# Transposed norm tiles of a piece's last group: copied inside SBUF instead of through DRAM

### Which function is being tuned?

```python
for l in range(2):                                   # D_MODEL 1024, D_FF 4096
    h = rmsnorm(x, norm1_g[l])
    z = h @ w_in[l]                                  # 1024 x 2304, split among three mixers
    y = concat([gmlp(z), conv31(z), conv3(z)])       # u * (tril(W_s) v + b); GLU, conv, norm, silu; gated conv
    x = x + y @ w_out[l]
    h = rmsnorm(x, norm2_g[l])
    x = x + square(relu(h @ w_ff1[l])) @ w_ff2[l]    # the feed-forward
y = rmsnorm(x, norm_f_g)
```

### Which lines change?

Groups 0, 2, 5, 8, 11, 14 and 17 are the last of a piece. Their `h2s` is no longer stored to `hd`: one DMA copies it from SBUF to its place in `h2T`. It waits for the eviction and for the f1 units of the piece before, and it counts on the semaphore of the piece's last part. The tiles of a piece's earlier groups still go through `hd`, and are all loaded as soon as the f1 units of the piece before are done. The next writers of `uv` wait for the copy where there is one. Besides, the second layer's `norm2_g` row is loaded into `gb[1]` in iteration 9, behind the copy of group 8, and no longer at the start of iteration 10.

```diff
+def early_tiles(k, j):
+    t0, n = groups1(k)[j]
+    cut = tile0(last_group(k)) - FT0[k]
+    return t0, min(t0 + n, cut) - t0
...
+        def h2s_read(eng, m):
+            k = ending(m)
+            if k is None:
+                eng.wait_ge(S.hds, 16 * kept(m))
+            else:
+                j = len(groups1(k)) - 1
+                eng.wait_ge(S.h2l[j], 16 * h2_loads(k, j))
...
             def load_h2(k, j):
-                t0, n = groups1(k)[j]
+                t0, n = early_tiles(k, j)
+                if n <= 0:
+                    return
+                sp.wait_ge(S.p_f1, b1(k))
+                sp.wait_ge(S.hds, 16 * kept(group_of(FLY[k], FT0[k] + t0 + n - 1)))
+                sp.dma_start(out=h2T[:, t0:t0 + n, :, :]..., in_=hd[FLY[k]][...]...).then_inc(S.h2l[j], 16)
+
+            def copy_h2(k):
+                m = last_group(k)
+                t0, n = tile0(m) - FT0[k], nt(m)
                 if k > 0:
                     sp.wait_ge(S.p_f1, b1(k))
-                sp.wait_ge(S.hds, 16 * (group_of(FLY[k], FT0[k] + t0 + n - 1) + 1))
-                sp.dma_start(out=h2T[...], in_=hd[FLY[k]][...]).then_inc(S.h2l[j], 16)
+                sp.wait_ge(S.a_nv, NC(qn2(m) + 1))
+                sp.dma_start(out=h2T[:, t0:t0 + n, :, :]..., in_=h2s[:, 0:n, :, :]...).then_inc(S.h2l[len(groups1(k)) - 1], 16)
...
-                    if kind == 1 and b == NBLK - 1 and i == n1u(k) - 1 and k + 1 < NK and len(groups1(k + 1)) > 1:
-                        load_h2(k + 1, 0)
+                    if kind == 1 and b == NBLK - 1 and i == n1u(k) - 1 and k + 1 < NK:
+                        for j in range(len(groups1(k + 1))):
+                            load_h2(k + 1, j)
...
             def second_norm(m):
-                store_h(m)
-                k = ending(m)
-                if k is not None:
-                    if k == 0 or len(groups1(k)) == 1:
-                        load_h2(k, 0)
-                    if len(groups1(k)) > 1:
-                        load_h2(k, 1)
+                if ending(m) is None:
+                    store_h(m)
+                else:
+                    copy_h2(ending(m))
...
-                if m == 10:
-                    sp.wait_ge(S.d_xn, NC(qn2(8) + 1))
-                    load_gb(1, 1)
...
                     second_norm(m - 1)
+                if m == 9:
+                    sp.wait_ge(S.d_xn, NC(qn2(8) + 1))
+                    load_gb(1, 1)
...
-                    act.wait_ge(S.hds, 16 * m)
+                    h2s_read(act, m - 1)
...
-                            dve.wait_ge(S.hds, 16 * m)
+                            h2s_read(dve, m - 1)
```

More of the change, by code:

```diff
@@ L164, in ending, with h2_loads, kept @@
     return None
+def early_tiles(k, j):
+    t0, n = groups1(k)[j]
+    cut = tile0(last_group(k)) - FT0[k]
+    return t0, min(t0 + n, cut) - t0
+def h2_loads(k, j):
+    c = 0
+    for i in range(k + 1):
+        ng = len(groups1(i))
+        if ng > j:
+            c += (1 if early_tiles(i, j)[1] > 0 else 0) + (1 if j == ng - 1 else 0)
+    return c
+def kept(m):
+    return sum(1 for i in range(m + 1) if ending(i) is None)
 def finals(k, t):
@@ L509, in load_h2 @@
             def load_h2(k, j):
-                t0, n = groups1(k)[j]
+                t0, n = early_tiles(k, j)
[3 more added lines that the diff above has]
+                sp.wait_ge(S.hds, 16 * kept(group_of(FLY[k], FT0[k] + t0 + n - 1)))
+                sp.dma_start(out=h2T[:, t0:t0 + n, :, :].rearrange("p t c n -> p t (c n)"),
+                             in_=hd[FLY[k]][FT0[k] + t0:FT0[k] + t0 + n].rearrange("t p f -> p t f")).then_inc(S.h2l[j], 16)
+            def copy_h2(k):
+                m = last_group(k)
+                t0, n = tile0(m) - FT0[k], nt(m)
                 if k > 0:
                     sp.wait_ge(S.p_f1, b1(k))
-                sp.wait_ge(S.hds, 16 * (group_of(FLY[k], FT0[k] + t0 + n - 1) + 1))
+                sp.wait_ge(S.a_nv, NC(qn2(m) + 1))
                 sp.dma_start(out=h2T[:, t0:t0 + n, :, :].rearrange("p t c n -> p t (c n)"),
-                             in_=hd[FLY[k]][FT0[k] + t0:FT0[k] + t0 + n].rearrange("t p f -> p t f")).then_inc(S.h2l[j], 16)
+                             in_=h2s[:, 0:n, :, :].rearrange("p t c n -> p t (c n)")).then_inc(S.h2l[len(groups1(k)) - 1], 16)
             def load_gb(l, i):
@@ L907, in f1 @@
                 if b == 0 and uh == 0 and hc == 0:
-                    pe.wait_ge(S.h2l[j], 16 * sum(1 for x in range(k + 1) if len(groups1(x)) > j))
+                    pe.wait_ge(S.h2l[j], 16 * h2_loads(k, j))
                 if u >= 2:
```

### What does the profiler show before the change?

How to read it: one execution, slowest core, us unless ns; L and a number is a source line. 1 busy time by engine, 2 the same in 40 slices (tenths; PEclk the granted TensorE clock), 3 DMA queues, 4 the chain that set the end, 5 groups by cost and what they waited for, 6 DMA issues and landing times.

```text
span 1625.6 us, 29679 instructions; the slowest of 8 cores (1602.2 to 1625.6 us)
## 1 busy us (share of the span) xinstructions
PE 1460.5 (90%) x9434; PEld 885.5 (54%) x9434; DVE 977.5 (60%) x2124; ACT 629.5 (39%) x1298; POOL 285.7 (18%) x432
## 2 busy tenths in 40 slices
PE   5558876998899999899899999999998999998997
PEld 4426654666555555456556556556555455544554
DVE  3884775777774655666576565677476563642213
ACT  2224433344334424434335335335245244344333
POOL 5202211111211121311111111111112111112111
PEclk8779998999999999999999999999999999999999
DMA  9987999766679748999855589555468756669982
GB/s 169 181 183 102 184 138 211 146 104 138 101 177 190 141 72 144 171 194 236 163 79 123 81 168 229 123 79 121 76 147 217 129 93 83 119 116 231 144 116 83
DMA packets 172121, 231.72 MB, mean 143 GB/s; under 512 B 7262, under 2 KB 141634, under 8 KB 171970
## 3 DMA queue, kind: packets, MB, share of 16 engines
q0 software_dynamic: 135232, 131.09, 58.3%
q1 hardware_dynamic: 36738, 98.73, 19.0%
HBM read 313.87 MB, written 46.99 MB: 222 GB/s over the span
## 4 chain that ended last, share of the span: by engine, by line
PE 69%; DVE 10%; DMA 8%; issue 8%; ACT 3%; POOL 1%; DVEq 0%; ACTq 0%; SPq 0%; POOLq 0%
PE ps L916 24%; PE ps L931 23%; PE ps L667 10%; PE ps L848 7%; DMA hd<-uv 4%; DVE xn L1265 3%; PE ps L711 2%; DVE acc L1252 2%; DMA h2T<-hd 2%; DMA Win<-w_in 1%; PE ps L763 1%; DMA gb<-norm_g 1%; DVE XF L1452 1%; ACT L1093 1%; DVE ps L1400 1%
## 5 line engine op out<-in xcount | busy, mean ns | idle before, releaser
L916 PE MATMUL ps<-h2T,W 128*128 128x384 bf16 (+1 forms) x3328 | 516.6, 311 | 35.9 <-DMA h2T<-hd 25.6
L931 PE MATMUL ps<-W,aT 128*128 128x512 bf16 x2176 | 498.8, 383 | 27.1 <-DVE XF L1452 25.9
L916 PEld LDWEIGHTS ps<-h2T,W 128*128 128x128 bf16 x3328 | 326.8, 100 | 195.9 <-issue 51.0
L1252 DVE SCALAR_TENSOR_TENSOR acc<-G,cA,acc 128x256 f32<-128x256 f32 x960 | 399.9, 477 | 0.7 <-issue 0.3
L1452 DVE TENSOR_TENSOR XF<-ps,XF 128x512 f32<-128x512 f32 x272 | 187.2, 689 | 311.7 <-PE ps L931 311.4
L931 PEld LDWEIGHTS ps<-W,aT 128*128 128x128 bf16 x2176 | 212.1, 99 | 271.8 <-issue 42.7
L1140 ACT ACTIVATE rlt<-ps 128x384 bf16<-128x384 f32 (+1 forms) x416 | 186.8, 450 | 384.7 <-PE ps L916 383.1
L1559 POOL DMA_DIRECT2D W<-w_ff x224 | 170.3, 764 | 834.3 <-PE ps L931 449.9
L667 PE MATMUL ps<-hT,Win 128*128 128x256 bf16 (+1 forms) x2016 | 236.4, 272 | 10.3 <-DMA Win<-w_in 5.4
L667 PEld LDWEIGHTS ps<-hT,Win 128*128 128x128 bf16 x2016 | 191.9, 100 | 52.9 <-issue 15.5
L1155 ACT ACTIVATE aT<-rlt 128x384 bf16<-128x384 bf16 (+1 forms) x416 | 194.9, 475 | 0.0
(11 more groups left out here) (119 smaller groups left out, 701.2 us busy)
## 6 DMA issues: line engine op xcount, KB each, us to landing
W<-w_ff POOLq DMA_DIRECT2D x224, 512.0 KB, 9.8
XF<-xm SPq DMA_DIRECT2D x34, 512.0 KB, 12.0
xm<-XM SPq DMA_DIRECT2D x16, 1024.0 KB, 5.1
xf<-XF SPq DMA_DIRECT2D x17, 512.0 KB, 15.1
y<-XF SPq DMA_DIRECT2D x17, 512.0 KB, 4.4
XM<-xin SPq DMA_DIRECT2D x8, 1024.0 KB, 10.3
hd<-uv SPq DMA_DIRECT2D x16, 512.0 KB, 10.5
XM<-xf SPq DMA_DIRECT2D x8, 1024.0 KB, 11.3
```

The lines of the kernel that those rows point to most:

```text
L916: ins = pe.matmul(ps[u % 2][:, 0:n], lhsT=W[uh][:, c, hc % 4 * 128:(hc % 4 + 1) * 128], rhs=h2T[:, t0:t0 + n_t, c, :], start=(c == 0), sto ...
L931: ins = pe.matmul(ps[2 + u % 2][:], lhsT=aT[:, c, t * 128:(t + 1) * 128], rhs=W[2 + half][:, c, :], start=(c == 0), stop=(c == 7))
L1252: ins = dve.scalar_tensor_tensor(out=dst, in0=src, scalar=bcw(l, k, c), in1=dst, op0=ALU.mult, op1=ALU.add)
```

### How fast was the old version?

| what | value |
|---|---|
| time, median of 3 runs | 1624.57 us (1619.6 to 1624.67) |
| profiled execution | 1627.2 us, span of its slowest core 1625.6 us |
| spans of the 8 cores | 1602.2 to 1625.6 us |
| TensorE matmul (PE) busy | 1460.5 us, 90% of the span |
| VectorE / ScalarE / GpSimd busy | 60% / 39% / 18% |
| mean granted TensorE clock, core 0 | 0.963 |
| 18 stores of `h2s` to `hd`, issue to landing | 3.8 / 10.5 / 19.6 us (min / median / max) |
| 13 loads of `h2T` from `hd` | 3.7 / 10.6 / 13.4 us |
| 4 loads of the weight rows `gb` | 7.7 / 9.5 / 15.8 us |

### What was predicted before the run?

TensorE, busy 90% of the span, bounds the kernel, so only its gaps can be won: 20 us from four gaps, some 3 us from slow matmuls, about 4 us lost again, giving 1606 us, range 1597 to 1618 us.

### What happened to the run time?

Change in run time: -0.82%.

The changed kernel took 1607.87 us (median of 5 runs, 1604.04 to 1613.64) beside 1624.57 us: a ratio of 0.9918, 95% interval [0.9888, 0.9947]. In the two profiled executions the mean of the 8 cores' spans was 1617.0 us before and 1597.8 us after. Disturbed runs are left out of the ratios and of the means of spans, though not of the medians: without them the kernel before took 1622.1 us in the median, and 14.2 us were won instead of 16.7.

What follows compares the result with a forecast made beforehand.

Steps and rivals of the forecast that it cites:

- the four gaps: TensorE's idle times: three feed-forward waits for transposed-norm loads, 25.6 us together, and 5.4 us for iteration 10's norm weight row.
- the other four pieces: Pieces whose transposed-norm loads land in time before the feed-forward; nothing gained for them.
- Second piece: Piece 1, TensorE's 12.5 us gap: load expected to land around 266 instead of 273.4 us, taking 7 us.
- First and last piece: Piece 0: copy as long as store, only the load goes, 4 us; end of mixers: load leaves path, about 3.5 us.
- The slow matmuls behind a gap: Matmuls following TensorE's shorter gaps: a few slow ones spared, some 3 us.
- The norm row: Iteration 10, TensorE idle before the transposes: weight row loaded an iteration early gives all of its 5.4 us.
- What was given back: About 4 us lost again to VectorE, which used the gaps to run ahead, and to the spread of cores.
- The feared loss: Copies landing late at seven places: ScalarE, then TensorE lose 2 us each or more; near 1632 us; slower overall: 0.05.

### Why was the prediction right, and where it was not?

The prediction was 1606 us in a range of 1597 to 1618; measured were 1607.87 us. The direction and the size were right, but that the number came so close is partly luck: two of the four gaps were judged wrongly, one too low by 1 to 4 us and one too high by over 4 us, and these errors cancelled.

- **The main cause.** TensorE waited in three places for the feed-forward's transposed norm, 22.3 us in the mean of 8 cores, and after the change 4.5 us. Two different things cured that, and each was tried by itself. With nothing changed but the order of two loads at the second piece, and all data still going through DRAM, the kernel took 1615.15 us, 9.7 us less than before. With copies on chip for the first and the last piece alone it took 1615.60 us, 9.2 us less. Together they cover the 16.7 us that the change won; in the mean of the 8 cores' spans they took off 7.6 and 7.7 us, and all copies with the norm row loaded in its old place 15.4 us. For the other four pieces, whose loads were in time, the prediction counted nothing, and no run shows a gain on the whole from copies there: iteration 10 got 5.5 us shorter with them, iteration 9 4.0 us longer.
- **Second piece: the right gap, the wrong reason.** The prediction took the 12.5 us of idling for the price of a store and a load in a row, and expected the load behind the copy to land late enough to leave 5 us. What cost was the queue: SyncE's wait for the store to land, in program order, also held the load of the piece's first two tiles, which were in DRAM long before, and the first units needed only these. In the kernel before, the last units that read the buffer ended at 245.2 us, and both loads were issued at 259.52 us. Issued at once, the load landed in time. The iteration lost 10.6 us where 7 were forecast for it; with the order alone mended it lost 10.3 us (8.3 to 8.5 us beside two other kernels of the same chip that leave this iteration as it was). A second copy on chip was not needed there.
- **First and last piece: right.** At the first, 4 us were forecast: the iteration lost 5.3 us, and TensorE's idling on core 0 went from 9.6 to 4.1 us, for a copy takes about as long as a store did, and only the load went. Behind the mixers 3.5 us were forecast, and 2.8 us went. The slow matmuls behind a gap, put at 3 us in all, are in these numbers: at the second piece the first 16 took 3.24 us on core 0 before and 1.91 us on core 3 after.
- **The norm row: wrong.** All of its 5.4 us were counted as won by the earlier load. With the copies kept and the row loaded in its old place the kernel took 1609.11 us beside 1607.87; and where both were tried on one chip, with the stores of iteration 9 held back as told below, 1599.41 beside 1598.66 us. The earlier load is worth about 1 us at most, within the scatter of the runs. The row's wait in iteration 10 had gone without it (0.4 us in the mean beside 4.7), and iteration 10 with it: the 5.5 us by which it got shorter are what was forecast, but they came with the copies. Moved alone, in the kernel before, the load gave 1626.54 us beside 1624.84 for the slowest core, though 5.2 us in the mean of the cores' spans.
- **What was given back: 4 us were forecast and 4.0 us came, but not from there.** The prediction named VectorE and the spread of the cores. It was iteration 9, 4.0 us longer; 3.0 us of it are TensorE's wait for the next piece's weights, 4.1 us beside 1.1 in the mean of 8 cores. The SyncE queue, no longer held by a store, started 3 MB of stores and 2.5 MB of loads about 6 us sooner, beside the weights. With these held until the weights had landed (on another chip), that wait was 0.5 us and the iteration took 85.0 instead of 89.8 us.
- **The feared loss did not come.** ScalarE's wait for the buffer that the copy or the store still reads was 39.1 us on core 0 before and 34.6 us after (19.5 for stores, 15.1 for copies); in the mean of 8 cores it was 31.7 and 26.5 us.

Not settled is why the norm row's load, issued in its old place, lands in about 8 us with the copies and in 13 to 14 us without. The wait added to hold back the stores did not bring the slow landing back, so the shift of those transfers does not explain it.

### What carries over to other kernels?

Before a transfer is shortened, look at what else stands behind its wait on the issuing queue: of the 16.7 us won here, the order of two loads, tried by itself, is worth 9.7. The Trainium skill, DMA: Bandwidth & Descriptors, Anatomy of one DMA, says that DMA engines do not wait on semaphores, but the sequencer that issues does, before it dispatches; the trace agrees, with two loads issued together at 259.52 us behind the wait for a store, of which one could have gone 14 us earlier; with the order changed it was issued 0.7 us behind that store. And a queue that is freed starts its next transfers sooner: look what these run beside, since most of the 4.0 us lost in iteration 9 were lost that way.

### What was not expected of the hardware?

- A load of weights that mostly lands in 8.6 us (median) landed in 39.3 us in iteration 9 of the changed kernel (chain of waits, core 3), and in 40 us in the kernel before too (core 2). The DMA engines' busy share, as the profile counts it, was 1.03 to 1.13 there (windows of 40 us from 640 to 760 us, core 2, before). The weights are issued from GpSimd, the stores from SyncE, and holding SyncE's back helped: the trace agrees with the Trainium skill, DMA: Bandwidth & Descriptors, Issuing engines are not separate DMA queues, that both run on the same 16 DMA engines.

The chain of the kernel after, core 3, and of the kernel before, core 2:

```profile
108.83 7.56 DMA h2T<-uv
...
695.73 39.34 DMA W<-w_ff
```

```profile
707.16 40.13 DMA W<-w_ff
```

- The norm row, 512 KB to all partitions, took 23.0 to 26.8 us to land in that stretch of the changed kernel, by core, and 8.1 us in the mean when the kernel with the same copies loaded it at the start of iteration 10.
- A copy of 512 KB inside SBUF is not quick beside other traffic: 7.6 us at the first piece (chain above), where the store to DRAM had taken 9.4 us.
